# Attention ticks of branch A: the product with values issued before the scores

## The diff under test

In the list of steps for a tick, the product with values of the earlier pair moves from behind the softmax to directly behind the turn. Where the scores are not early (all pairs of branch A, and the first pair after them), TensorE thus does turn, product, scores, where it did turn, scores, product. Where they are early it still does scores, turn, product. On VectorE the take-out of the product moves ahead of the maxima in every such tick.

```diff
             if 0 <= i - 2 < len(units):
                 steps.append(("turn_p", i - 2))
+            if 0 <= i - 3 < len(units):
+                steps.append(("pv", i - 3))
             if paired and not early:
                 steps.append(("scores_pair", i))
             if paired:
                 steps.extend([("softmax", i), ("softmax", i + 1)])
-            if 0 <= i - 3 < len(units):
-                steps.append(("pv", i - 3))
             if paired and units[i][0] == "A":
                 steps.extend([("divide", i), ("divide", i + 1)])
```

## The computation

```
z = rmsnorm(x) @ w_in                          # queries, keys, values, gates
# branch A, per block of 128 queries
s = einsum("bqkgd,bskd->bkgqs", qi, k) * scale
p = softmax(s);  o = einsum("bkgqs,bskd->bqkgd", p, v)
# branch B, per group: keys at a dilation inside a window
s = where(valid, einsum("bqghd,bqgjhd->bqghj", qi, kg) * scale, -inf)
o = einsum("bqghj,bqgjhd->bqghd", softmax(s), vg)   # groups combined by their denominators
x = x + (sigmoid(ga) * (oA @ w_a_out) + sigmoid(gb) * (oB @ w_b_out)) @ w_out
x = x + square(relu(rmsnorm(x) @ w_up)) @ w_down;  y = rmsnorm(x)
```

## Where the time went without the edit

| what | value |
|---|---|
| time, median of 3 runs | 1090.08 us (1088.72 to 1090.6) |
| the profiled execution's own time | 1089.77 us |
| its span in the trace | 1087.9 us |
| TensorE matmul (PE) busy | 1062.8 us, 98% |
| TensorE weight load (PEld) busy | 944.4 us, 87% |
| VectorE (DVE) busy | 663.8 us, 61% |
| ScalarE (ACT) busy | 527.5 us, 48% |
| GpSimd (POOL) busy | 512.6 us, 47% |
| chain that ended last, by engine | PE 93%, DVE 4%, issue 2%, ACT 1% |
| granted TensorE clock, mean | 0.997 |

### Its profile

One profiled execution on the slowest core, in us unless ns is written; L12 is line 12 of the kernel. 1 busy time (PEld: TensorE's weight loads), 2 busy tenths in 40 slices (PEclk: granted clock), 3 DMA queues, 4 the chain that ended last, 5 costly groups with the idle time before them and its releaser, 6 DMA issues.

```text
span 1087.9 us, 16484 instructions
## 1 busy us (share of the span) xinstructions
PE 1062.8 (98%) x5946; PEld 944.4 (87%) x5946; DVE 663.8 (61%) x1046; ACT 527.5 (48%) x1015; POOL 512.6 (47%) x258
## 2 busy tenths in 40 slices
PE   7999999999999999999999899999999999999996
PEld 6877788887889999999888888989898989899895
DVE  6466544655543335321724897877868687787776
ACT  6626555555665312221405753636363654646364
POOL 5422011020203320440914497777687777776773
PEclk9999999999999999999999999999999999999999
DMA  9511020202002211130530231312121121313102
GB/s 301 192 40 39 1 78 1 79 1 79 1 12 68 82 39 46 52 97 4 203 124 1 78 97 59 97 58 76 59 77 59 59 95 39 100 54 96 58 19 116
DMA packets 53494, 77.10 MB, mean 71 GB/s; under 512 B 5696, under 2 KB 32704, under 8 KB 53440
## 3 DMA queue, kind: packets, MB, share of 16 engines
q1 hardware_dynamic: 51216, 72.61, 20.5%
q10 hardware_dynamic: 2224, 3.77, 1.0%
HBM read 73.17 MB, written 3.19 MB: 70 GB/s over the span
## 4 chain that ended last, share of the span: by engine, by line
PE 93%; DVE 4%; issue 2%; ACT 1%; DMA 0%; DVEq 0%; SPq 0%; ACTq 0%
PE unit_ps L966 13%; PE unit_ps L968 12%; PE unit_ps L967 12%; PE score_ps L1137 4%; PE score_ps L1136 4%; PE score_ps L1134 4%; PE out_ps L1110 3%; PE turn_ps L1086 3%; PE out_ps L1167 3%; PE out_ps L1169 3%; PE out_ps L1168 3%; PE turn_ps L1167 2%; PE turn_ps L1168 2%; PE turn_ps L1169 2%; PE unit_ps L1137 2%; PE unit_ps L1136 2%
## 5 line engine op out<-in xcount | busy, mean ns | idle before, releaser
L883 POOL TENSOR_TENSOR ring_lo<-ring_whole,ring_hi 128x512 fp32r<-128x512 f32 x108 | 142.8, 1344 | 365.2 <-ACT ring_hi L1271 365.1
L966 PE MATMUL unit_ps<-ring_hi,act_hi 128*128 128x512 f32 x336 | 144.0, 429 | 1.4 <-DVE act_lo L2145 1.4
L967 PE MATMUL unit_ps<-ring_lo,act_hi 128*128 128x512 f32 x336 | 132.1, 393 | 0.0
L968 PE MATMUL unit_ps<-ring_hi,act_lo 128*128 128x512 f32 x336 | 132.0, 393 | 0.0
L914 POOL TENSOR_TENSOR lo_B<-raw_B,w_hi 128x1024 fp32r<-128x1024 f32 x32 | 92.9, 2903 | 39.9 <-ACT w_hi L1280 31.9
L966 PEld LDWEIGHTS unit_ps<-ring_hi,act_hi 128*128 128x128 f32 x336 | 75.2, 224 | 16.6 <-issue 7.0
L966 PE MATMUL unit_ps<-act_hi,ring_hi 128*128 128x384 f32 x256 | 87.0, 340 | 0.3 <-DVE mix_part L2077 0.2
L968 PE MATMUL unit_ps<-act_hi,ring_lo 128*128 128x384 f32 x256 | 85.7, 335 | 0.0
L967 PE MATMUL unit_ps<-act_lo,ring_hi 128*128 128x384 f32 x256 | 85.6, 334 | 0.0
L968 PEld LDWEIGHTS unit_ps<-ring_hi,act_lo 128*128 128x128 f32 x336 | 75.2, 224 | 9.7
L967 PEld LDWEIGHTS unit_ps<-ring_lo,act_hi 128*128 128x128 f32 x336 | 76.1, 226 | 7.9
(11 more groups left out here) (309 smaller groups left out, 2980.9 us busy)
## 6 DMA issues: line engine op xcount, KB each, us to landing
raw_A<-in_w_up SPq DMA_DIRECT2D x32, 512.0 KB, 4.5
raw_B<-in_w_down SPq DMA_DIRECT2D x32, 512.0 KB, 3.3
ring_whole<-in_w_in SPq DMA_DIRECT2D x48, 256.0 KB, 4.7
ring_whole<-in_w_in SPq DMA_DIRECT2D x64, 128.0 KB, 3.0
ring_whole<-in_w_out SPq DMA_DIRECT2D x16, 256.0 KB, 3.9
xT<-in_x_turned SPq DMA_DIRECT2D x16, 192.0 KB, 4.0
x_in<-in_x_prompt SPq DMA_DIRECT2D x4, 512.0 KB, 7.6
ring_whole<-in_w_a_out SPq DMA_DIRECT2D x16, 128.0 KB, 2.8
```

Source lines behind the costliest of these rows:

```text
L883: pool.tensor_tensor(ring_lo[:, slot, :], ring_whole[:, slot, :], ring_hi[:, slot, :].bitcast(F32), ALU.subtract).then_inc(lo_cut, 1)
L966: pe.matmul(out, sta[0], mov[0], start=first, stop=False)
L967: pe.matmul(out, sta[0], mov[1], start=False, stop=False)
L968: return pe.matmul(out, sta[1], mov[0], start=False, stop=last)
```

## Expected

The prediction took TensorE to bound the kernel where the change acts. It summed -0.5 us for borders and +1.5 us for waits to +1 us, about 1091 us, and predicted 1090.8 us, range 1087.5 to 1094.5.

## On the chip

The edit hardly moved the run time (+0.49%).

| | before | after |
|---|---|---|
| median time, 5 runs each | 1089.54 us | 1094.47 us |
| the profiled execution's own time, span | 1089.77 us, 1087.9 us | 1096.4 us, 1094.6 us |
| TensorE busy | 1062.8 us | 1063.8 us |

The ratio is 1.0049, 95% interval 1.0034 to 1.0064: the change makes the kernel slower by about 4.9 us. Whole executions of one kernel spread by up to 3 us here, in part for a reason told at the end. The losses are therefore also read from lags: the lag of an instruction is how much later it starts than the same instruction in the trace of the kernel before, both counted from the start of the span.

What follows compares the result with a forecast made beforehand.

Steps and rivals of the forecast that it cites:

- its side, slower: Whole kernel: the outcome of a time slower than before, beyond the within-0.2% band; given a chance of 0.32.
- the wait of the early ticks: Later class ticks: VectorE's earlier take-out costs TensorE about 0.35 us in half to all six pairs, +1 to +2 us.
- Borders: Branch A on TensorE: equally many, similar borders between tile shapes in either order; at most 2 us, put at -0.5 us.
- Later scores in branch A: Branch A: scores come about 1 us later, absorbed by the two ticks before their turn; no term in the sum.
- The strongest way to the other side: Later pairs: VectorE's delay passes through ScalarE's queue in all 15, 0.4 us each, giving 1096 us.

## Review

### Why the prediction was wrong

**The outcome.** The kernel is 4.9 us slower. The main cause is not branch A's order on TensorE but what the same edit does to VectorE in the ticks after branch A, where TensorE's order is unchanged: VectorE takes out the earlier product (copies it out of PSUM) before it looks for the maxima, waits for TensorE to finish that product, and hands the delay to ScalarE's queue, whose late copies TensorE then waits for. With the change in those ticks alone, where TensorE and ScalarE keep every instruction in its place, the kernel was 6.3 us over before (1095.73 us); by its trace 4.3 us of that had gathered when the last class pair was done. With the change in branch A and the first band pair alone it was 2.2 us over (1091.63 us), 1.1 us by its trace. The largest single term is the last class pair: with the change in that tick alone TensorE stood for 2.58 us, and the kernel was 3.5 us over before (1092.95 us).

**The mechanism was foreseen.** The prediction named this chain, take-out, maxima, exponentials, copy, next product, and its side, slower. Moving the copy ahead of one gate and two cuts in ScalarE's stream, with nothing else touched, cut TensorE's wait from 2.58 to 1.14 us. That shows the last link.

**The term that was mis-sized** is the wait of the early ticks. The prediction took one class tick for all: a delay of 0.8 us, a spare time of 0.46 us, a loss of 0.35 us, times three to six class pairs, +1 to +2 us, and entered +1.5 in its sum. The loss in the early ticks was 4.2 us by the lag between the traces, and very uneven: behind the class pairs 0.21, 0.14 and, behind the last one, 2.53 us; behind two band pairs, which the sum left out, 0.43 and 0.94 us; nothing in the others.

Even the tick that was read lost 0.14 us and not 0.35. The maxima began 0.77 us late, as forecast, but the exponentials 0.43 us late, since VectorE's last operation on the maxima took 0.17 us where it had taken 0.51. The product can begin about 0.1 us after the end of the copy that it reads (348.89 and 348.78 us with that copy put ahead in the last class pair, where TensorE waited for it). It had begun at 280.37 us (280.44 in the row of the chain), 0.39 us after its copy's end at 279.98, so that about 0.3 us were spare.

In the last class pair the delay was 2.55 us: the earlier product was one of 16 matmuls that ended 1.6 us after the maxima used to start, and its take-out one of 1.10 us where the tick that was read had 0.28. And nothing was spare: the copy had run from 345.99 to 346.57 us and the product begun 0.1 us later, at 346.67, since eight exponentials, a gate and two cuts of weights kept ScalarE busy without a gap from 341.43 us.

**The last class pair could be read beforehand.** A list of the product's starts beside the ends of the copies they read, over all ticks, would have shown which tick had no spare time. One tick can't stand for its kind where the queue of another engine differs from tick to tick.

**Borders.** The prediction put the borders between kinds of matmul at -0.5 us for twenty pairs. They gave nothing: a tick took 2.45 us from its turn to its projection in either order. With the change in branch A and the first band pair alone the lag grew by 0.2 us from the second changed product to the last one inside branch A, all of it in one tick, where the product waited for a copy.

**Later scores in branch A.** The prediction expected the two ticks before the turn to absorb them, and put this at nothing. Mostly they did; 1.1 us were lost by the trace of the kernel with this part of the change alone. About 0.3 us fell on the first changed product, which no longer had the scores between itself and the turn and waited for ScalarE's copy, 0.2 us on the one tick just named, and 0.6 us on the first band pair, where ScalarE's exponentials had shifted behind the later scores and put the copy behind them and two cuts.

**The strongest way to the other side** that the prediction named, the delay passing through ScalarE's queue in all 15 later pairs at 0.4 us each, gave 1096 us. The measured 1094.5 us lies nearer to that than to the forecast of 1090.8. The chain was the same, the even spread was not: only five of the 15 pairs lost anything, and one of them over half.

**What stays open.** The times of the two halves of the change add up to 8.5 us over before, against 4.9 us for the whole, while the lags in the traces add up. The mean granted clock of each run goes with this in part. With the change in the last class pair alone, three runs at 0.998 took 1091.6 to 1092.0 us, and three at 0.995 or 0.996 took 1093.9 to 1094.3. The whole change took 1093.5 to 1094.5 us in three runs at 0.998 and about 1096.4 in two at 0.996. No run of either half was above 0.997, so their medians hold such a loss, and the median of the whole change does not. But in the kernel before, runs at 0.997 took no longer than runs at 0.998. So the clock as the cause of the 8.5 us fits, and isn't shown; nor is what makes it fall in one execution and not in another.

### What to carry to other kernels

Where one list of steps drives several in-order engines, moving a step for one engine moves it for all; go through the queue of each engine, also in the stretches where the engine that the edit was made for keeps its order. Don't put an instruction that waits for the bounding engine (the take-out of a product) ahead of one that the next engine in the chain is already able to use (the maxima of scores that are ready). Slack belongs to a tick, not to a kind of tick: take it from every one, and price the one that has none.

### What the runs showed of the hardware

**An engine's queue passes a delay on whole.** In the kernel after, ScalarE's first exponential of the last class pair came 2.53 us late, and the copy behind it 2.52 us late. Probabilities turned by 347.63 us were copied at 352.08 us, behind instructions that had nothing to do with them. The Trainium skill, "TensorE: Matmul & The Clock Gate", Architectural detail, says that ScalarE and VectorE are strict first-in, first-out. The traces agree: only a new order of ScalarE's program brought the copy forward, and on VectorE the maxima of scores that were ready stood behind the take-out until 345.90 us.

**A wait of TensorE can cost twice, and not in every execution.** In the kernel with the change in the early ticks alone the granted clock fell as the wait of 2.58 us at the last class pair ended. Its windows (stretch, us, PE busy, granted clock, DMA share, GB/s):

```profile
350.00:351.00 1.00, 0.03 (x2) 0.87 0.00 0
351.00:352.00 1.00, 1.00 (x10) 0.50 0.00 0
...
354.00:355.00 1.00, 1.00 (x7) 0.92 0.00 0
```

At 0.50, the lower of the two levels (1.2 GHz), the product of 16 matmuls took 1.98 us instead of 1.09, and the lag grew by 1.48 us while TensorE was busy. After the same wait in the kernel with the change in the last class pair alone the clock stayed at 1.00:

```profile
346.00:352.00 6.00, 3.42 (x32) 1.00 0.00 1
352.00:358.00 6.00, 5.76 (x45) 1.00 0.01 3
```

A second place of this kind is the entry to the MLP, where TensorE waits about 2.2 us for VectorE in every trace. The clock fell there in four of the six traces: in those of the whole change, of the change in branch A and the first band pair alone, of the last class pair with the copy put ahead, and of the kernel before, whose windows read

```profile
610.00:616.00 6.00, 4.14 (x19) 0.77 0.01 4
616.00:622.00 6.00, 6.00 (x34) 0.94 0.00 0
```

It did not fall there with the change in the early ticks alone or in the last class pair alone, and in these two the lag shrank by 1.2 us from there to the end (5.69 to 4.5, and 3.15 to 1.92). So the same short wait leaves the clock alone in one execution and halves it in another. The Trainium skill, "TensorE: Matmul & The Clock Gate", What's actually happening, has the half-rate clock as the default that activity releases; the traces agree so far as inside the program the clock fell only at or behind these waits.
